# Another order of banks, copies and scans in the attention stage of a hybrid LRU and sparse-attention block

## What was changed

The first layer of the compression (`hidden`) accumulates in bank 3 where it used bank 4, which the query projection holds; it waits for the input gates' Tanh that reads bank 3, and the wait for the scaled queries moves behind it, to their transposes. The second bank of the turned probabilities becomes 4, the attention output's bank becomes 3, the second half of the attention's output projection goes to bank 4. On ScalarE the table load for the exponential moves behind the copies of keys and queries; the copies of the first two turned units move ahead of `z_copy(1)` and the Tanh of the compression; the six scaled diagonals (`gate_diag`) are issued in three pairs at other places, and the square of the LRU's output moves behind the compressed exponentials. On VectorE the second, third and fourth scans each move later. On TensorE `values(0)` moves ahead of the sums over the squares of the compressed keys, and `gate_sum` waits for another count of diagonals.

```
-    B_Z, B_KT, B_QT, B_HID = 5, (6, 7), 2, 4
-    B_S, B_PT, B_O, B_GP, B_CB = (0, 1), (2, 3), 4, 7, 6
+    B_Z, B_KT, B_QT, B_HID = 5, (6, 7), 2, 3
+    B_S, B_PT, B_O, B_GP, B_CB = (0, 1), (2, 4), 3, 7, 6
-    B_SS, B_OUTL, B_OUTN, B_GATE = 1, 5, (0, 3), 7
+    B_SS, B_OUTL, B_OUTN, B_GATE = 1, 5, (0, 4), 7
...  ScalarE
         z_copy(0)
-        sc.activation(root[:, 6:7], eps[:], ACT.Exp)
         for b in range(2):
             act.wait_ge(kt_mm, b + 1)
             sc.activation(k_st[:, b, 0, :], bank(B_KT[b]), ACT.Identity, scale=gk[:, b:b + 1]).then_inc(k_hi, 1)
         act.wait_ge(qt_mm, 1)
         sc.activation(q_st[:, 0], ...).then_inc(q_hi, 1)
+
+        sc.activation(root[:, 6:7], eps[:], ACT.Exp)
...
         prob(2)
         prob(3)
+        pt_copy(0)
+        pt_copy(1)
         z_copy(1)
         act.wait_ge(gl_poly, 1)
         sc.activation(gl_q[:], gl_q[:], ACT.Tanh, scale=GELU_A).then_inc(gl_tanh, 1)
-        pt_copy(0)
-        pt_copy(1)
...
         sc.activation(kc_r[:], ...).then_inc(kc_full, 1)
+        def diagonals(n):
+            act.wait_ge(mod_step, 2 * KC + 2 * n + 2)
+            for j in range(2 * n, 2 * n + 2):
+                sc.activation(gate_diag[:, j, :], ident[:], ACT.Copy, scale=g_col[:, j:j + 1]).then_inc(gp_out, 1)
+
+        diagonals(0)
         pt_copy(6)
         pt_copy(7)
         sc.activation(root[:, 3:4], eps[:], ACT.Exp)
-        act.wait_ge(lru_h_ready, CT)
-        sc.activation(y_sq[:, 0, :]..., lru_h[:, :, S0:S], ACT.Square).then_inc(l_sq, 1)
-        act.wait_ge(mod_step, 2 * KC + 4)
-        for j in range(4):
-            sc.activation(gate_diag[:, j, :], ident[:], ACT.Copy, scale=g_col[:, j:j + 1]).then_inc(gp_out, 1)
         act.wait_ge(cs_sub, 1)
         for a in range(PAIRS):
             sc.activation(c_s[:, a, :], c_s[:, a, :], ACT.Exp, ...).then_inc(cs_exp, 1)
         sc.activation(root[:, 7:8], eps[:], ACT.Sqrt)
-        act.wait_ge(mod_step, 2 * KC + 6)
-        for j in range(4, 6):
-            sc.activation(gate_diag[:, j, :], ident[:], ACT.Copy, scale=g_col[:, j:j + 1]).then_inc(gp_out, 1)
+        act.wait_ge(lru_h_ready, CT)
+        sc.activation(y_sq[:, 0, :]..., lru_h[:, :, S0:S], ACT.Square).then_inc(l_sq, 1)
+        diagonals(1)
         act.wait_ge(ct_mm, 1)
         sc.activation(c_pt[:]..., ps[0:CW, B_CB, :], ACT.Copy).then_inc(cpt_ready, 1)
+        diagonals(2)
...  VectorE
         lru_scan(0)
-        lru_scan(1)
         for b in range(2):
             ...                                       # low parts of the keys, then of the queries
-        lru_scan(2)
+        lru_scan(1)
...
         add_bias(0)
         add_bias(1)
-        lru_scan(3)
+        lru_scan(2)
         factor(0)
         factor_column(1)
         add_bias(2)
         add_bias(3)
         dve.wait_ge(gl_sq, 1)
         v.scalar_tensor_tensor(out=gl_q[:], ...).then_inc(gl_poly, 1)
+        lru_scan(3)
         factor(2)
         factor(3)
...  TensorE
         def hidden(half):
...
-            pe.wait_ge(qn_ready, 1)
+            pe.wait_ge(rg_tanh, 3 * CT)
...
-        pe.wait_ge(rg_tanh, 3 * CT)
+        pe.wait_ge(qn_ready, 1)
         for j in range(2):
             last = flip(bank(B_QT)[:, j * P:(j + 1) * P], qn[:, j * P:(j + 1) * P], ident[:])
...
-            pe.wait_ge(gp_out, 5 + 2 * half)
+            pe.wait_ge(gp_out, 3 + 4 * half)
...
         turn(4)
         turn(5)
+        values(0)
         pe.wait_ge(kc_sq, 1)
         ...
         last.then_inc(kc_ss, 1)
-        values(0)
         turn(6)
         turn(7)
```

More of the change, by code:

```diff
@@ L533, in act_program @@
         sc.activation(root[:, 3:4], eps[:], ACT.Exp)
[L534 to L538, removed]
         act.wait_ge(cs_sub, 1)
@@ L542, in act_program @@
         sc.activation(root[:, 7:8], eps[:], ACT.Sqrt)
-        act.wait_ge(mod_step, 2 * KC + 6)
-        for j in range(4, 6):
-            sc.activation(gate_diag[:, j, :], ident[:], ACT.Copy, scale=g_col[:, j:j + 1]).then_inc(gp_out, 1)
+        act.wait_ge(lru_h_ready, CT)
+        sc.activation(y_sq[:, 0, :].rearrange("p (c n) -> p c n", c=CT), lru_h[:, :, S0:S], ACT.Square).then_inc(l_sq, 1)
+        diagonals(1)
         act.wait_ge(ct_mm, 1)
         sc.activation(c_pt[:].rearrange("p k n -> p (k n)"), ps[0:CW, B_CB, :], ACT.Copy).then_inc(cpt_ready, 1)
+        diagonals(2)
         act.wait_ge(l_ss, 1)
```

## What the kernel has to compute

```
h = rms_norm(x) * (1 + scale) + shift                  # shift, scale, gate from silu(c) @ w_ada + b_ada
x_lru, z_lru, q, k_cmp, v_cmp, k_slc, v_slc, k_win, v_win, gate_logits, z_nsa = split(h @ w_in)
# LRU branch
xc = causal_depthwise_conv(x_lru);  r, i = sigmoid(xc @ w_a + b_a), sigmoid(xc @ w_x + b_x)
a = exp(-8 r softplus(-lam));  h_t = a_t h_(t-1) + sqrt(1 - a^2) * (i * xc)     # the scan over time
y_lru = rms_norm(h_lru) * silu(z_lru)
# attention branch: compressed, selected, windowed (with 8 blocks and topk 16 every block is selected)
kc = rms_norm(gelu(blocks(k_cmp) @ w1) @ w2);  vc = gelu(blocks(v_cmp) @ w1) @ w2
o_b = softmax(q k_b / 8 - slope * dist, causal) @ v_b      for the branches b = cmp, slc, win
y_nsa = rms_norm(g0 * o_cmp + g1 * o_slc + g2 * o_win) * silu(z_nsa)
out = x + gate * (concat(y_lru, y_nsa) @ w_out)
```

## Where the time went without the edit

| | |
|---|---|
| median of 3 runs | 137.81 us (137.51 to 138.45) |
| profiled execution | 137.34 us, span of the slowest core 135.5 us |
| spans of the 8 cores | 133.4 to 135.5 us |
| busy | PE 115.7, DVE 109.4, ACT 89.6, POOL 16.8 us |
| granted TensorE clock | 0.994 to 1.000 |
| PE busy in tenths, 40 slices | 3702199999999999999999999967999997999680 |
| ACT | 4197963567635666796369599999404999698500 |
| DMA | 2999999999999999999999882059999999950003 |

### Profiler output for the unedited kernel

How to read it: one execution, slowest core, us unless ns; L and a number is a source line. 1 busy time by engine, 2 the same in 40 slices (tenths; PEclk the granted TensorE clock), 3 DMA queues, 4 the chain that set the end, 5 groups by cost and what they waited for, 6 DMA issues and landing times.

```text
span 135.5 us, 2034 instructions; the slowest of 8 cores (133.4 to 135.5 us)
## 1 busy us (share of the span) xinstructions
PE 115.7 (85%) x698; PEld 80.1 (59%) x698; DVE 109.4 (81%) x259; ACT 89.6 (66%) x168; POOL 16.8 (12%) x27
## 2 busy tenths in 40 slices
PE   3702199999999999999999999967999997999680
PEld 1101087888888888888675556636655565663450
DVE  5857499999989966589979996289969999965591
ACT  4197963567635666796369599999404999698500
POOL 6500000000000007900000000008910000000000
PEclk9999999999999999999999999999999999999999
DMA  2999999999999999999999882059999999950003
GB/s 79 250 274 284 339 338 353 342 344 335 325 329 343 350 332 306 312 330 357 339 339 343 307 261 97 5 213 264 285 312 334 341 360 248 366 230 0 0 0 77
DMA packets 7707, 36.06 MB, mean 266 GB/s; under 512 B 1041, under 2 KB 1425, under 8 KB 5394
## 3 DMA queue, kind: packets, MB, share of 16 engines
q1 hardware_dynamic: 7538, 35.81, 80.7%
q10 hardware_dynamic: 160, 0.13, 0.4%
HBM read 35.68 MB, written 0.26 MB: 265 GB/s over the span
## 4 chain that ended last, share of the span: by engine, by line
PE 66%; DVE 10%; ACT 10%; DMA 8%; issue 2%; SPq 1%; DVEq 0%
PE ps L963 26%; DMA xt<-x_rows 8%; PE ps L989 6%; PE ps L997 6%; PE ps L990 5%; PE ps L1044 5%; PE ps L948 3%; PE ps L1011 3%; PE ps L1020 3%; PE ps L1101 2%; ACT xt L357 2%; PE ps L1109 1%; PE ps L1089 1%; ACT pt L494 1%; ACT sc_sb L488 1%
## 5 line engine op out<-in xcount | busy, mean ns | idle before, releaser
L963 PE MATMUL ps<-h_hl,a_hi 128*128 128x512 f32 x96 | 24.7, 406 | 0.0
L963 PEld LDWEIGHTS ps<-h_hl,a_hi 128*128 128x128 f32 x96 | 18.7, 196 | 4.3 <-ACT h_hl L382 0.3
L643 DVE CUSTOM_DVE_ANT_0 ada_w<-ada_w,c_b,cols_sb 128x1024 f32<-128x1024 f32 x16 | 20.5, 1281 | 0.6 <-issue 0.4
L948 PE MATMUL ps<-ident,xt 128*128 128x128 f32 x32 | 6.6, 334 | 9.5 <-DVE xt L635 6.7
L374 ACT ACTIVATE a_hi<-a_raw 128x768 fp32r<-128x768 f32 x7 | 5.9, 849 | 11.5 <-DMA a_raw<-w_a 10.2
L963 PE MATMUL ps<-h_hl,a_lo 128*128 128x512 f32 x48 | 13.3, 415 | 0.0
L989 PE MATMUL ps<-kv_hi,h_hl 128*128 128x512 f32 x32 | 12.7, 397 | 0.0
L990 PE MATMUL ps<-kv_hi,h_hl 128*128 128x512 f32 x32 | 12.5, 390 | 0.0
L948 PEld LDWEIGHTS ps<-ident,xt 128*128 128x128 f32 x32 | 4.8, 168 | 12.5 <-issue 7.9
L326 POOL TENSOR_SCALAR bias<-bias 64x512 f32<-64x512 f32 x2 | 5.1, 2572 | 45.9 <-DVE h_hl L662 45.8
L963 PEld LDWEIGHTS ps<-h_hl,a_lo 128*128 128x128 f32 x48 | 9.2, 200 | 1.9
(11 more groups left out here) (220 smaller groups left out, 239.6 us busy)
## 6 DMA issues: line engine op xcount, KB each, us to landing
ada_w<-ada SPq DMA_DIRECT2D x16, 512.0 KB, 14.3
w<-w SPq DMA_DIRECT2D x2, 2048.0 KB, 30.5
out_w<-w_o SPq DMA_DIRECT2D x4, 1024.0 KB, 19.9
a_raw<-w_a SPq DMA_DIRECT2D x8, 384.0 KB, 15.5
gate_r<-gate_rows SPq DMA_DIRECT2D x3, 1024.0 KB, 16.3
q_w<-w_q SPq DMA_DIRECT2D x2, 1072.0 KB, 24.4
xt<-x_rows SPq DMA_DIRECT2D x4, 512.0 KB, 6.6
kv_raw<-w_kv SPq DMA_DIRECT2D x2, 1024.0 KB, 19.0
```

The source lines that it names most:

```text
L643: v.tensor_tensor_reduce(out=r[:, part], in0=r[:, part], in1=c_b[:], scale=0.5, scalar=b_col[:, part, k:k + 1], op0=ALU.mult, op1=ALU.add, ...
L948: last = flip(dst[:, t * P:(t + 1) * P], xt[:, t, k * P:(k + 1) * P], ident[:])
L963: return mm(dst, w[k % A_HL][:, m * P:(m + 1) * P], h[:, k, :], start=start, stop=stop)
```

## A guess before measuring

Behind the projections one chain through TensorE, VectorE and ScalarE was taken to bind, not the transfers. Gaps of 3.8 us less the losses gave net about 2.7 us of 137.8; slightly reduced, 135.3 us, range 134.3 to 136.6.

## On the chip

Faster: a run takes 2.6% less time than it did.

The ratio of the kernel after to the kernel before is 0.9739, with a 95% interval of 0.9698 to 0.9779: 3.6 us less than 137.57 us (3.0 to 4.2), that is about 134.0 us. The profiled execution took 133.78 us. The prediction had said 135.3 us with a lower bound of 134.3.

What follows compares the result with a forecast made beforehand.

Steps and rivals of the forecast that it cites:

- removed gaps: TensorE's idle gaps behind the projections: first layer, scores, compressed keys' sums and last values, together 3.8 us saved.
- given-back time: Losses set against the gaps: second scan 0.6 us, two diagonals about 0.3 us, rounding of handovers 0.2 us.
- The first layer's wait: TensorE, compressed first layer: its 1.93 us wait for the scaled queries goes, and the scores begin 1.9 us earlier.
- The sums' gap: TensorE, compressed keys' sums: the 0.78 us gap there is filled by putting the values in front.
- the last values' gap: TensorE, ahead of the last values: the 1.07 us gap closes with both orders at ScalarE's end changed.
- The scan in the score stage: VectorE: a second scan of 1.2 us within the score stage, about 0.6 us of it reaching the last scores.
- Two diagonals ahead of the last probability copies: ScalarE: two diagonals now precede the last two probability copies, about 0.3 us of wait for the second values.
- Handovers: Between engines: rounding of handovers, 0.2 us given back.
- a cut of 0.2 us because gaps reopen: On the net of about 2.7 us: a little taken off, as gaps of this kind reopen partly, giving 135.3 us.
- the second scan's move: VectorE: second scan behind low parts of keys and queries, which earlier scores need; two scans took 4.42 us ahead of them.
- The prediction's way to a slower kernel: VectorE: scans of 2.2 us beside GpSimd delay first biases and all four factors, 138.7 us; slower by over 1%: 0.03.

Runs made afterwards that it cites:

- the six variants: The kernel before with the bank alone changed, and five kernels after with the first layer's wait, scans, ScalarE orders, exponentials or values put back; stretches 46.01 to 48.40 us.

## Afterwards

### Why the direction was right and the range too high

**The main cause.** The kernel became 3.6 us faster (ratio 0.9739, 0.9698 to 0.9779) because three waits of TensorE in the attention stage went away. From TensorE's first query-projection matmul to the start of VectorE's last addition, called the stretch here, it takes 46.26 us where it took 49.43 us, 3.17 us less (each the same on all cores to some hundredths of a us): three parts of it became 2.10, 0.61 and 0.98 us shorter, and one became 0.55 us longer. The largest is the wait of the compression's first layer for the scaled queries, whose bank it shared: with that wait alone put back into the kernel after, the stretch was 48.40 us, 2.14 us more. The first values ahead of the compressed keys' sums are worth 0.7 us (46.97 us with that order undone), and the copy of the turned compressed probabilities ahead of the last two diagonals 0.94 us (46.95 with both of ScalarE's orders at the end undone, 46.01 with only the exponentials late).

**The step that failed: the sum of the small terms.** The prediction listed 3.8 us of removed gaps and 1.1 us of given-back time, net 2.7 us, and took a little more off, down to 2.5 us of 137.8. The stretch gained 3.17 us, so the mechanism was right in the main and the sum was 0.67 us short. The terms, as measured:

- *The first layer's wait, put at 1.9 us.* Measured 2.10 us (from start to start) and 2.14 us (put back alone). The profile's idle bracket, 1.93 us, counts from the modelled end of the last matmul; back to back, the next one starts 0.17 us before that end (the first layer of the kernel after, at 89.76 us against 89.93).
- *The sums' gap, put at 0.78 us, and the last values' gap, put at 1.07 us.* The first gap lies between the transposes of the z projection and the LRU's output projection: 10.44 us before, 9.83 us after, and 9.58 us in the kernel after once the two diagonals no longer stand ahead of the last probability copies, so it was worth about 0.86 us. From the turned compressed probabilities to the last values it became 0.98 us shorter.
- *The scan in the score stage, put at 0.6 us of loss.* Measured 0.55 us net: from the first turned probabilities to the transposes of the z projection it is 4.40 us before and 4.95 us after. With all scans back in their places and everything else as after it was 4.29 us, so the moved scan costs 0.66 us and the reordered copies bring 0.11 us. The size held, the stated reason did not. The prediction let the copies make the third and fourth factors 0.6 us earlier; counted from the first turned probabilities the third factor starts at 0.58 us before and at 0.56 us with the scans put back and the copies in their new order. What became earlier were the next transposes (1.93 us against 2.46), and the fourth scores behind them wait for VectorE (3.40 us against 3.51, and 4.06 us with the moved scan).
- *Two diagonals ahead of the last probability copies, put at 0.3 us.* Measured 0.25 us: TensorE has a new wait of 0.22 us there, and without these diagonals the stretch was 46.01 us.
- *Handovers, 0.2 us, and a cut of 0.2 us because gaps reopen.* Neither rests on a row, and no stretch shows either: where no other engine was late the stretches before and after agree to 0.05 us. These 0.4 us and the 0.2 us of the first term are most of the 0.67 us by which the sum was short.

What is left, 3.6 against 3.17 us, no run ties to the change. It lies ahead of the query projection, where both kernels have the same instructions: the projection's median start over the cores was 82.32 us before and 81.95 us after, and 82.40 to 82.72 us in the six variants, on another chip. The interval of the ratio holds 3.17 us as well. A sum of 3.2 us instead of 2.5 would have given 134.6 us, inside the range of 134.3 to 136.6; the rest of the way down to 134.0 us is this earlier start (0.37 us) and the median of the kernel before, 137.57 us over six executions where the prediction counted from 137.8. So it took both the short sum and this second part, which no row of the kernel before shows, to leave the range.

**What held.** The prediction named the second scan's move as what lets the scores start earlier, and the 2.1 us are kept at the scores only since that scan moved as well. With the bank and its wait changed alone in the kernel before, TensorE waited 0.97 us ahead of the scores for the low part of the queries (what ScalarE's rounded copy of them leaves over, computed on VectorE), behind two scans of 4.42 us, and the stretch gained 1.1 us. With everything but the scans it gained 2.8 of the 3.17 us, as the moved scans win 1.04 us there and lose 0.66 us later.

**What was credited wrongly.** The prediction closed the 1.07 us gap ahead of the last values by two new orders on ScalarE, the compressed exponentials ahead of the LRU's square and four diagonals, and the copy of the turned compressed probabilities ahead of the last two diagonals. Only the second does it. With the square and the four diagonals again ahead of the exponentials, and the copy still ahead of the last diagonals, the stretch was 46.01 us, 0.25 us shorter than with the full change. The exponentials run beside TensorE's output projection of the LRU (3.5 us): in the kernel after their scaled results are there at 120.39 us and TensorE takes them at 122.02 us, 1.6 us of room. In the kernel before ScalarE had idled 0.66 us for VectorE's last gate product, which the two diagonals need, and the copy, which doesn't need it, stood behind them.

**The prediction's way to a slower kernel.** It had the scans run at 2.2 us each beside GpSimd's products, the second one delay the first biases and the moved one the factors behind it, for 138.7 us. The first two scans did take 2.27 and 1.84 us, but the second ended at 98.66 us, and VectorE then waited 0.50 us for the first scores, so no bias was delayed. The moved scan ran alone in 1.22 us and cost the 0.66 us above.

### What to carry to other kernels

Add up a change to an engine's idle gaps by start-to-start distances of two pieces of back-to-back work, before and behind the gap, and not by the profile's idle brackets; and mark a loss that no row shows as a guess: here 0.4 us of such terms were not there. A removed wait is worth its size only up to the next input of the same work: here 2.1 us at the first layer were 1.1 us at the scores until VectorE's order changed too. Where several orders change around one gap, ask which instruction the late one actually stood behind: the exponentials had 1.6 us of room, the copy behind two waiting diagonals had none.

### What the runs showed of the hardware

A scan of 512 steps took 1.2 us alone and up to 2.3 us while GpSimd multiplied, and GpSimd paid as well. Instructions on the tile of the LRU's inputs, of the kernel before and then of the one after (minimum, median and maximum in ns):

```profile
L337 POOL TENSOR_TENSOR lru_c<-lru_c,lru_h x4: 1293/1754/2219, 92.0 to 96.7; 128x512 f32<-128x512 f32 x4
L779 DVE TENSOR_TENSOR_SCAN lru_h<-lru_d,lru_c x3: 1209/2227/2271, 93.4 to 99.3; 128x512 f32<-128x512 f32 x3
```

```profile
L337 POOL TENSOR_TENSOR lru_c<-lru_c,lru_h x4: 1272/1282/2199, 91.7 to 96.3; 128x512 f32<-128x512 f32 x4
L782 DVE TENSOR_TENSOR_SCAN lru_h<-lru_d,lru_c x4: 1217/1528/2275, 93.0 to 104.0; 128x512 f32<-128x512 f32 x4
```

With one scan fewer beside them the four products took 5.91 us where they took 6.84, and the median product fell from 1754 to 1282 ns; with the scans alone put back they took 6.82 us again. The queries' low part, which reads PSUM and one tile of SBUF, took 0.41 us beside GpSimd (after) and behind it (before). The Trainium skill, SBUF — State Buffer, section "SBUF: two separate sides", states that VectorE and GpSimd share one pair of ports, which an instruction of VectorE with two SBUF inputs and a GpSimd instruction that reads SBUF hold in turn for their whole length. The traces agree: a scan reads two tiles of SBUF and took up to 1.06 us longer beside a product, the low part has one SBUF input and did not. So moving the second scan behind the low parts also gave GpSimd 0.9 us, and no run shows that this shortened the time.

An idle time that the profile puts down to "issue" can be a wait for another engine: in all three kernels that have the sums over the compressed keys ahead of the first values (the kernel before, that kernel with the bank alone changed, and the kernel after with this order undone) TensorE starts the sums 0.10 to 0.11 us behind the end of VectorE's low part of those keys.
